# Three block products of each half as one 512-column product per high and low pair

### What is the reference?

```python
proj = u @ w_in                                   # (512, 2048) @ (2048, 8192)
q, k, v, z = split(proj)                          # 16 q and k heads of 128, 8 v heads of 256
logits = q @ k.T * scale + rel_bias; masked where k_pos > q_pos
p = softmax(logits).reshape(8 pairs, 2, ...)
a = p[:, 0] - lam * p[:, 1]
o = rms_norm(a @ v, subln_g) * (1 - lam_init)
y = (o * silu(z)) @ w_out                         # (512, 2048) @ (2048, 2048)
return layer_norm(alpha * x + y)
```

### What does the change do?

Steps 1, 2 and 5 of each half (pairs 1 to 7) take high by high and high by low with one instruction: in the first half the weights' high part stays and the moving operand is the high and the low part of x side by side, 2x256 columns; in the second half x's high part stays and the weights' two parts move. The result is 2x256 columns, a whole bank, so these steps write to `att` (step 1 to banks 2 and 3, steps 2 and 5 to banks 0 and 1); low by high is added to the first 256 columns. ScalarE and VectorE then add the two column halves into sums kept in SBUF. The closing additions of a half are reordered, and TensorE's waits follow the new use of banks. The sums of x are laid out so that a high and its low part can be named by one access pattern.

```diff
+        big = sb("big", [P, D * ST + 4 * QE])
+        sums = nc.alloc_sbuf_tensor_at("sums", [P, D * ST + 4 * QE], F32R, offset=big_at)
+        x_extra = sums[:, D * ST:D * ST + 4 * QE]
...
+        def wide_banks(step):
+            return att[:, WIDE[step]:WIDE[step] + 2].rearrange("p b (l n) -> p b l n", l=2)
+
+        def both_x(step, c, kk):
+            kind, i = X_OF[step]
+            block = SUM_AT[i] if kind == "sum" else i
+            k = 2 * SK * c + SK * (block % 2) + kk
+            at = HALF_SEQ if block >= 2 else 0
+            if kind == "block":
+                return xg_split[:, :, k, at:at + HALF_SEQ]
+            if c == 1:
+                return xg_split[:, :, X_ROOM[i] + kk, HALF_SEQ:SEQ]
+            low, high, width = k * SEQ + at, D * ST + i * QE + kk * HALF_SEQ, D * ST + 4 * QE
+            return bass.AP(sums, low, [[width, P], [high - low, 2], [1, HALF_SEQ]])
...
 # ScalarE
+            def take_third_low(p, h):
+                act.wait_ge(quarter_done, slots_before(p) + h * PHASE + 2 * BLOCKS)
+                nc.scalar.activation(kept_third, wide_banks(1)[:, :, 1], ACT.Copy).then_inc(third_low, 1)
-            def keep_fifth(p, h):
+            def take_fifth_low(p, h):
                 act.wait_ge(quarter_done, slots_before(p) + h * PHASE + 3 * BLOCKS)
-                nc.scalar.activation(kept_fifth, region_of(h, 2), ACT.Copy).then_inc(fifth_kept, 1)
+                nc.scalar.activation(kept_fifth, wide_banks(2)[:, :, 1], ACT.Copy).then_inc(fifth_low, 1)
...
 # VectorE
+            def keep_third(p, h):
+                dve.wait_ge(third_low, phase_number(p, h) + 1)
+                nc.vector.tensor_tensor(kept_third, wide_banks(1)[:, :, 0], kept_third, ALU.add).then_inc(third_kept, 1)
+            def keep_fifth(p, h):
+                dve.wait_ge(fifth_low, phase_number(p, h) + 1)
+                nc.vector.tensor_tensor(kept_fifth, wide_banks(2)[:, :, 0], kept_fifth, ALU.add).then_inc(fifth_kept, 1)
             def less_sum(p, h):
-                nc.vector.tensor_tensor(kept_first, kept_first, kept_fifth, ALU.add).then_inc(first_more, 1)
             def finish_upper(p, h):
-                nc.vector.tensor_tensor(region_of(h, 1), region_of(h, 1), kept_fifth, ALU.add).then_inc(upper_done, 1)
+                dve.wait_ge(third_kept, phase_number(p, h) + 1)
+                nc.vector.tensor_tensor(region_of(h, 1), kept_third, kept_fifth, ALU.add).then_inc(upper_done, 1)
             def finish_corner(p, h):
-                nc.vector.tensor_tensor(kept_first, kept_first, region_of(h, 4), ALU.subtract).then_inc(first_less, 1)
-                nc.vector.tensor_tensor(region_of(h, 4), region_of(h, 4), kept_sum, ALU.subtract).then_inc(corner_done, 1)
+                nc.vector.tensor_tensor(kept_sum, kept_sum, region_of(h, 4), ALU.subtract).then_inc(sum_less, 1)
+                nc.vector.tensor_tensor(region_of(h, 4), region_of(h, 4), kept_fifth, ALU.add).then_inc(corner_done, 1)
+            def begin_lower(p, h):
+                dve.wait_ge(sum_less, phase_number(p, h) + 1)
+                dve.wait_ge(quarter_done, slots_before(p) + h * PHASE + 6 * BLOCKS)
+                nc.vector.tensor_tensor(kept_sum, wide_banks(5)[:, :, 0], kept_sum, ALU.add).then_inc(lower_begun, 1)
             def finish_lower(p, h):
-                dve.wait_ge(first_less, phase_number(p, h) + 1)
+                dve.wait_ge(lower_begun, phase_number(p, h) + 1)
                 dve.wait_ge(quarter_done, slots_before(p) + (h + 1) * PHASE)
-                nc.vector.tensor_tensor(region_of(h, 5), region_of(h, 5), kept_first, ALU.add).then_inc(lower_done, 1)
+                nc.vector.tensor_tensor(region_of(h, 5), wide_banks(5)[:, :, 1], kept_sum, ALU.add).then_inc(lower_done, 1)
...
 # TensorE, product(p, j)
-                    elif h == 0 and step == 1:
-                        pe.wait_ge(v_moved, 2 * p)
-                        pe.wait_ge(max_ready, p * (2 * ST))
-                    elif step < 2:
-                        pe.wait_ge(q_moved, 2 * p + step + 1)
+                    elif step == 0:
+                        pe.wait_ge(q_moved, 2 * p + 1)
+                    elif step == 1:
+                        if h == 0:
+                            pe.wait_ge(first_v_moved, ST)
+                            pe.wait_ge(max_ready, p * (2 * ST))
+                        else:
+                            pe.wait_ge(o_ready, p * ST)
+                    elif step == 2:
+                        if h == 0:
+                            pe.wait_ge(v_moved, 2 * p)
+                        else:
+                            pe.wait_ge(lower_done, phase_number(p, 0) + 1)
+                    elif step == 4:
+                        pe.wait_ge(*((v_moved, 2 * p) if h == 0 else (q_moved, 2 * p + 2)))
...
-                    elif step == 4:
+                    elif step == 5:
                         pe.wait_ge(fifth_kept, phase_number(p, h) + 1)
-                    elif step == 5:
+                        if h == 1:
+                            pe.wait_ge(max_ready, p * (2 * ST) + 6)
+                    elif step == 6:
                         pe.wait_ge(sum_kept, phase_number(p, h) + 1)
...
-                        if h == 0:
+                        if wide and h == 0:
+                            mm(dst, w[0][:, kk, part], both_x(step, c, kk), first, False)
+                            last = mm(dst[:, 0], w[1][:, kk, part], xs[0][:, kk], False, final)
+                        elif wide:
+                            mm(dst, xs[0][:, kk, part], both_w[:, :, kk], first, False)
+                            last = mm(dst[:, 0], xs[1][:, kk, part], w[0][:, kk], False, final)
+                        elif h == 0:
...
 # TensorE, the scores of a pair (after slots 18 and 21) and the weighting of v (after slot 6)
+                        pe.wait_ge(third_kept, phase_number(p, 1) + 1)
+                if t == 2 and not first_pair(p):
+                    pe.wait_ge(fifth_kept, phase_number(p, 1) + 1)
...
+                if tiles[0] == 0 and not last_pair(p):
+                    pe.wait_ge(third_kept, phase_number(p + 1, 0) + 1)
...
+WIDE = {1: 2, 2: 0, 5: 0}
```

More of the change, by code:

```diff
@@ L95, in diff_layer @@
         big_at = nc.sbuf_base
[L96 to L99, removed]
+        big = sb("big", [P, D * ST + 4 * QE])
+        sums = nc.alloc_sbuf_tensor_at("sums", [P, D * ST + 4 * QE], F32R, offset=big_at)
+        sums_low = sums[:, 0:D * ST].rearrange("p (k s) -> p k s", k=KT)
+        x_extra = sums[:, D * ST:D * ST + 4 * QE]
+        r_rows = big[:, 0:D * ST].rearrange("p (s d) -> p s d", s=ST)
+        g = big[:, 0:D * ST].rearrange("p (k s) -> p k s", k=KT)
         x_raw = g
@@ L102, in diff_layer @@
         w_split = sb("w_split", [P, RING, 2, QE], F32R)
-        x_extra = sb("x_extra", [P, 4 * QE], F32R)
         operands_at = nc.sbuf_base
@@ L136, in diff_layer @@
         x_res = sb("x_res", [P, ST, NC])
-        kept_first, kept_fifth, kept_sum = (x_res[:, i].rearrange("p (g n) -> p g n", g=2) for i in range(3))
+        kept_first, kept_fifth, kept_sum, kept_third = (x_res[:, i].rearrange("p (g n) -> p g n", g=2) for i in range(4))
         ident = sb("ident", [P, P])
@@ L265, in diff_layer @@
         fifth_less = sem("fifth_less")
-        first_more = sem("first_more")
-        first_less = sem("first_less")
+        third_low = sem("third_low")
+        third_kept = sem("third_kept")
+        fifth_low = sem("fifth_low")
+        sum_less = sem("sum_less")
+        lower_begun = sem("lower_begun")
         upper_done = sem("upper_done")
@@ L447, in sum_high, with sum_low @@
                 return x_extra[:, i * QE:(i + 1) * QE].rearrange("p (k n) -> p k n", k=SK)
-            k = 0 if i < 2 else 2 * SK
-            return xg_split[:, i % 2, k:k + SK, HALF_SEQ:SEQ]
+            if i in FREED:
+                return x_block(sums_low, c, SUM_AT[FREED[i]])
+            return xg_split[:, 0, X_ROOM[i]:X_ROOM[i] + SK, HALF_SEQ:SEQ]
+        def sum_low(c, i):
+            if c == 1 and i in X_ROOM:
+                return xg_split[:, 1, X_ROOM[i]:X_ROOM[i] + SK, HALF_SEQ:SEQ]
+            return x_block(sums_low, c, SUM_AT[i])
         def x_block(of, c, block):
@@ L460, in x_operand @@
                 return [x_block(xg_split[:, l], c, i) for l in range(2)]
-            return [sum_high(c, i), x_block(sums_low[:], c, SUM_AT[i])]
+            return [sum_high(c, i), sum_low(c, i)]
         def chunk_part(j):
@@ L796, in x_sum_hi @@
                     act.wait_ge(quarter_done, EARLY if i < 2 else VZ + 6)
+                    if i in FREED:
+                        act.wait_ge(x_sums_ready, 4 * c + SUM_SPLITS.index(FREED[i]) + 1)
                 nc.scalar.activation(sum_high(c, i), x_block(x_raw, c, SUM_AT[i]), ACT.Copy).then_inc(sum_hi, 1)
@@ L942, in slot @@
                 h, r = j // PHASE, j % PHASE
+                if r == 2 * BLOCKS:
+                    take_third_low(p, h)
+                if r == 3 * BLOCKS:
```

(51 more changed lines are left out.)

### What did one profiled run look like?

The page is one execution under the profiler, slowest core; times in us unless marked ns, Lnnn a source line. Parts: engine busy times, 40 slices in busy tenths (PEclk is TensorE's granted clock), DMA queues, the critical chain, the costliest instruction groups (busy, mean ns, idle before and its releaser), DMA issues.

```text
span 884.3 us, 16368 instructions
## 1 busy us (share of the span) xinstructions
PE 878.1 (99%) x6170; PEld 827.9 (94%) x6170; DVE 670.2 (76%) x1002; ACT 447.6 (51%) x681; POOL 283.4 (32%) x496
## 2 busy tenths in 40 slices
PE   9999999999999999999999999999999999999997
PEld 8888999999999999999999999999999988888886
DVE  5687767877787778777877786778677877875986
ACT  4444465555554555454545454555455562665511
POOL 1301515052505250525052515250525135230033
PEclk9999999999999999999999999999999999999999
DMA  9822676775778577757785768585857683997733
GB/s 308 312 95 87 127 206 141 223 161 178 148 217 168 167 157 220 162 162 163 221 159 160 166 217 167 155 166 186 169 156 166 240 275 121 236 178 250 255 144 113
DMA packets 54093, 161.40 MB, mean 183 GB/s; under 512 B 9760, under 2 KB 11808, under 8 KB 53808
## 3 DMA queue, kind: packets, MB, share of 16 engines
q0 software_dynamic: 24928, 71.37, 39.4%
q1 hardware_dynamic: 24720, 80.49, 25.9%
q10 hardware_dynamic: 4416, 9.18, 3.0%
HBM read 143.66 MB, written 13.15 MB: 177 GB/s over the span
## 4 chain that ended last, share of the span: by engine, by line
PE 96%; DVE 2%; DMA 0%; ACT 0%; issue 0%; SPq 0%; DVEq 0%; ACTq 0%
PE proj L1679 77%; PE att L1679 19%; DMA w_raw<-w_in_tiles_dram 0%; DVE w_split L1132 0%; DVE w_split L1116 0%; DVE scratch L1269 0%; DVE big L1671 0%; DVE scratch L1296 0%; ACT scratch L859 0%; DVE scratch L1252 0%; DVE xg_split L1408 0%; DVE last_stats L1657 0%; DVE operands L1247 0%; DVE proj L1203 0%; DVE scratch L1289 0%
## 5 line engine op out<-in xcount | busy, mean ns | idle before, releaser
L764 ACT ACTIVATE w_split<-w_raw 128x1024 fp32r<-128x1024 f32 x196 | 207.4, 1059 | 229.6 <-PE proj L1679 215.7
L1116 DVE TENSOR_TENSOR w_split<-w_raw,w_split 128x1024 fp32r<-128x1024 f32 x196 | 238.5, 1220 | 106.4 <-ACT w_split L764 105.4
L1679 PE MATMUL proj<-w_split,xg_split 128*128 128x256 f32 (+1 forms) x1696 | 260.2, 298 | 0.1
L1679 PE MATMUL proj<-xg_split,w_split 128*128 128x256 f32 (+1 forms) x1648 | 252.9, 295 | 0.1
L1679 PEld LDWEIGHTS proj<-w_split,xg_split 128*128 128x128 f32 x1696 | 236.6, 191 | 9.7 <-DVE operands L1247 0.5
L1679 PEld LDWEIGHTS proj<-xg_split,w_split 128*128 128x128 f32 x1648 | 229.8, 191 | 7.8 <-issue 0.3
L654 POOL DMA_DIRECT2D scratch<-scratch x256 | 127.6, 592 | 38.8 <-DVE scratch L1296 33.3
L1679 PE MATMUL proj<-w_split,sums_low 128*128 128x256 f32 (+1 forms) x496 | 137.8, 293 | 0.0
L1679 PE MATMUL proj<-sums_low,w_split 128*128 128x256 f32 x448 | 126.8, 283 | 0.0
L677 POOL DMA_DIRECT2D w_raw<-w_in_tiles_dram x84 | 73.9, 887 | 140.7 <-DVE w_split L1116 112.2
L1679 PEld LDWEIGHTS proj<-w_split,sums_low 128*128 128x128 f32 x496 | 94.9, 191 | 1.9
(11 more groups left out here) (187 smaller groups left out, 910.4 us busy)
## 6 DMA issues: line engine op xcount, KB each, us to landing
w_raw<-w_in_tiles_dram SPq DMA_DIRECT2D x98, 512.0 KB, 4.3
w_raw<-w_in_tiles_dram POOLq DMA_DIRECT2D x84, 512.0 KB, 5.3
w_raw<-w_out_tiles_dram SPq DMA_DIRECT2D x19, 512.0 KB, 4.0
w_raw<-w_out_tiles_dram POOLq DMA_DIRECT2D x12, 512.0 KB, 8.4
bias_by_distance<-bias_lines POOLq DMA_DIRECT2D x8, 640.0 KB, 6.1
scratch<-scratch POOLq DMA_DIRECT2D x128, 40.0 KB, 2.6
bias<-bias_by_distance POOLq DMA_DIRECT2D x8, 512.0 KB, 4.1
scratch<-scratch POOLq DMA_DIRECT2D x128, 32.0 KB, 2.1
```

Source lines behind the costliest of these rows:

```text
L764: nc.scalar.activation(split_view(a, 0), pair_raw(a), ACT.Copy).then_inc(w_hi, 1)
L1116: nc.vector.tensor_tensor(split_view(a, 1), pair_raw(a), split_view(a, 0).bitcast(F32), ALU.subtract).then_inc(w_ready, 1)
L1679: return nc.tensor.matmul(dst, lhsT, rhs, start=start, stop=stop, skip_group_check=True)
```

### What were the times without the change?

| what | before |
|---|---|
| median of 3 runs | 886.87 us (886.01 to 888.57) |
| profiled execution, its time | 886.1 us |
| profiled execution, its span | 884.3 us |
| TensorE matmul, busy | 878.1 us, 99%, 6170 instructions |
| TensorE weight load, busy | 827.9 us, 94%, 6170 instructions |
| VectorE, busy | 670.2 us, 76% |
| ScalarE, busy | 447.6 us, 51% |
| granted TensorE clock | 1.00 |

### What was expected?

The prediction took TensorE's gapless matmuls to bound the kernel: 672 x 12.9 ns = 8.7 us, all on the path, so 886.9 - 8.7 = 878.2 us; it forecast 878.4 us, range 876.0 to 881.5.

### Did it help?

Change in run time: -0.55%.

| what | before | after |
|---|---|---|
| median, run side by side (5 runs each) | 887.2 us (886.0 to 888.6) | 882.02 us (881.87 to 882.91) |
| ratio | | 0.9945 (0.9933 to 0.9956) |
| profiled execution, its time / span | 886.1 / 884.3 us | 882.91 / 881.1 us |
| TensorE matmul instructions | 6170 | 5498 |
| TensorE weight load, busy | 827.9 us, 94% | 792.8 us, 90% |

The account below looks back on a forecast made before the run.

Parts of the forecast that it names:

- TensorE bounds the kernel: Whole kernel: matmuls are 96% of the chain that ended last and follow one another without a gap through the pairs.
- no wait would be added: Pairs 1 to 7: added VectorE and ScalarE operations, about 0.7 us each, lie off TensorE's path.
- The two places called tight: Scores after slot 18: copy and addition about 1.4 us against 2.9 us; pair's end: gate moved by 269.4, banks needed about 271.
- The strongest way to the other side: VectorE, late at scores or pair's end, delays TensorE 1.8 us a pair, 12.6 us in all: about 891 us; slower: 0.04.
- 672 matmuls go: Three of seven steps, both halves of 7 pairs: one 256-column matmul removed and another widened to 512, 672 times.
- a replacement saves 12.9 ns: Changed steps: two 256-column matmuls cost 239.6 ns, one of 512 costs 226.7 ns; 672 savings give 8.7 us.
- a fixed part that is paid once instead of twice: Each merged pair of matmuls in the changed steps: explains the 12.9 ns saved, as the columns streamed stay the same.

### Why was the prediction wrong?

**The main cause.** TensorE alone bounds the kernel, and in a changed slot a matmul of 512 and one of 256 columns take 353 ns instead of the 346.5 ns that were added up from places where each width runs alone. The three 256-column matmuls that they replace took 3 x 119.8 = 359 ns, so that each replacement saves 6.5 ns and not 12.9 ns; 672 of them give 4.4 us of the measured 5.2 us (887.2 to 882.0 us, ratio 0.9945, 0.9933 to 0.9956; 3.9 to 5.9 us), where 8.7 us had been forecast. The extra time comes with the load of the 512-column matmul's weights while a 256-column one runs: with half of the columns left out of three in four of these loads, the kernel took 875.7 us, and two matmuls with such a load 340 ns.

**That TensorE bounds the kernel, and no wait would be added: right.** 96% of the chain that ended last is TensorE, as before, and in the profile after it waits for 2.9 us in the whole execution, nowhere in pairs 1 to 7. The two places called tight kept 1.2 us each: the third product is put away 1.2 us before the scores take its banks, the gate 1.2 us before the next pair's first product. VectorE's busy time rose by 17.9 us (670.2 to 688.1), and its share of that chain stayed at 2%. The strongest way to the other side, VectorE making TensorE wait, did not happen.

**That 672 matmuls go: right.** 6170 became 5498.

**That a replacement saves 12.9 ns, a fixed part that is paid once instead of twice: this step failed.** Two matmuls of 256 columns at 119.8 ns against one of 512 at 226.7 ns gave 12.9 ns, and 672 of these made the sum (878.2 us; the forecast says 878.4 us and gives no reason for the 0.2). Fewer matmuls for the same columns did save time, but neither the size nor the fixed part held. The two distances came from stretches in which one width follows itself; the changed slots alternate between them, and the sum of two steady distances isn't the distance of the mix. What the runs showed in its place:

- With the same work reordered, the eight matmuls of 512 columns first and the eight of 256 after them, a slot fell from 2.82 to 2.79 us and the kernel to 879.8 us (ratio to before 0.9915, 0.9898 to 0.9931). So the order costs, not the work.
- With the moving operand in one piece of 512 adjacent columns instead of two of 256 the kernel took 881.9 us, and with the result sent to the other half of the bank 882.3 us; the slot stayed at 2.82 us in both. Neither the two pieces nor the columns just written have a part in it.
- With half the stationary columns in three of four loads behind the 256-column matmuls the kernel took 875.7 us, and two matmuls with such a load 340 ns. With the same cut in the loads behind the 512-column ones it took 879.4 us, and the two matmuls 347 ns on average, between 340 and 357 ns from couple to couple.
- With the same cut in the steps where 256 columns follow 256, the distance fell from 119.8 to 114 ns and the kernel to 871.0 us.
- With the widths apart and every load whole, the first 256-column matmul behind a run of 512-column ones took 113 ns (mean of 84 slots), and the following ones 119 and 120 ns.

So the books are these. The shortest distances (from one start to the next) at which matmuls settled in any run are 113.3 ns for 256 columns, with half loads, and 226.7 ns for 512, with whole ones. That is twice as much for twice the columns, so that no fixed part of a matmul shows in these numbers. By them the 768 columns of one replacement would take 340 ns in either form. Whole loads behind 256 columns added 359 - 340 = 19 ns to the three matmuls before, some 6.5 ns each. The prediction's sum, 346.5 ns, has one such addition left of three; measured were 353 - 340 = 13 ns, twice as much. Halving the loads behind the 256-column matmuls took all of the 13 ns away, halving those behind the 512-column ones about half. The profile before had a warning: in the attention's burst seven matmuls of 512 columns, followed by seven of 256, took 2.45 us where the steady distances give 2.43 us, and the first five of the seven took 230 to 235 ns each.

The Trainium skill, "TensorE: Matmul & The Clock Gate", section "Back-to-back issue gap", gives N/2.4 + 2.5 ns for an isolated matmul, an estimate of 109 and 216 ns for the two widths here. The trace's shortest steady distances, 113.3 and 226.7 ns with a load for every matmul, decide otherwise. The section also says that in a stream of loads and matmuls both set the spacing; the runs with half loads agree. Its section "LDWEIGHTS (loading the stationary operand)" gives P/1.2 ns for P columns, 106.7 ns for 128 as an estimate, little less than the 113.3 ns of 256 moving columns; that would leave a load behind 256 columns hardly any room, and fits the place of the surplus, but no run here shows how long a load really takes.

**What stays open.** Why a whole load behind 256 columns costs 13 ns in the alternation and 6.5 ns where 256 columns follow 256, and why the loss shows mostly at the 512-column matmul that comes next (236 against 226.7 ns) and for some five matmuls after a change of width. With the widths apart this leaves about 0.02 us a slot. That a late load is caught up over the matmuls that follow would fit, but is not shown. A matmul that keeps the stationary operand of the one before it, without a load of its own, wasn't tried.

### What carries over to other kernels?

Where TensorE has no gaps, merging two matmuls into a wider one saves no fixed part here; it saves what a weight load adds behind a short matmul (6.5 ns a load in a stream of 256 columns), and a new mix of widths can take half of the saving back. Read the distance of starts from a stretch that has the mix and order that you will issue, or keep equal widths together (here 2.2 us of 882 for order alone). To see whether a "fixed cost per matmul" is the load, halve the stationary columns in one run, and look at single starts and not only at the mean: a mean of 347 ns stood here for couples of 340 to 357 ns.

### What was not expected of the hardware?

A weight load is not free behind a matmul in progress, but its cost depends on what runs around it. Behind 256 columns in a stream of 256, 128 stationary columns made the distance 119.8 ns, where it settled at 113 to 114 ns with 64. In a stream of 512, with whole loads, it was 226.7 ns, twice 113.3, and with half a load behind it in the alternation a 512-column matmul did not go below 227 ns either; a whole stream of 512 with half loads was not tried. In the alternation, whole loads behind the 256-column matmuls added 13 ns to the two matmuls, and half loads there nothing. In the stretches of 256 columns the loads' records last longer than the distance between matmuls (191 ns a load in the page before against 119.8 ns), so that the weight loads' busy share of 94% before and 90% after doesn't show this price by itself.
